# Loading each part of the up weights behind two chunks in place of one

### What is the reference?

```python
for l in range(DEPTH):
    h = rmsnorm(x, pre_mix_norm[l])
    q_r, k_r, v_r, g_r, q_s, k_s, v_s, gate_r, gate_s = jnp.split(h @ w_in[l], SPLIT_IDX, axis=-1)
    ret = silu(g_r) * retention_chunkwise(q_r, k_r, v_r)      # 4 heads, chunks of 128
    swa = swa_gqa_sinks(q_s, k_s, v_s, sinks[l])              # 8 heads, window of 128
    merged = sigmoid(gate_r) * (ret @ w_ret_out[l]) + sigmoid(gate_s) * (swa @ w_swa_out[l])
    x = x + rmsnorm(merged @ w_out[l], post_mix_norm[l])
    h = rmsnorm(x, pre_mlp_norm[l])
    u = jnp.square(jax.nn.relu(h @ w_up[l]))                  # 1024 x 4096
    x = x + rmsnorm(u @ w_down[l], post_mlp_norm[l])
```

### What does the change do?

The four transfers of a part (two values of j, two of i) were all issued in the even chunk. Now the two of j = 0 are issued in the even chunk and the two of j = 1 in the odd chunk that follows, at the same place of the order. Part 0, loaded ahead of the loop, is still loaded whole. Waits, buffers, bytes and the number of transfers stay as they are.

```diff
-    def part_load(e, s, t):
+    def part_load(e, s, t, jj=(0, 1)):
 
         if s < 16:
             q, hf = divmod(s, 2)
-            for j in range(2):
+            for j in jj:
                 for i in range(2):
                     e.dma_start(out=t[:, 2 * j + i, :].rearrange("p (k f) -> p k f", k=2),
                                  in_=w_up_d[j * 512 + hf * 256:j * 512 + hf * 256 + 256,
...
-            if c % 2 == 0 and c // 2 + 1 < NSF:
-                part_load(sp, c // 2 + 1, win[(c // 2 + 1) % 2])
+            if c // 2 + 1 < NSF:
+                part_load(sp, c // 2 + 1, win[(c // 2 + 1) % 2], (c % 2,))
```

### Where does the old version spend its time?

The page is one execution under the profiler, slowest core; times in us unless marked ns, Lnnn a source line. Parts: engine busy times, 40 slices in busy tenths (PEclk is TensorE's granted clock), DMA queues, the critical chain, the costliest instruction groups (busy, mean ns, idle before and its releaser), DMA issues.

```text
span 2001.2 us, 49713 instructions; the slowest of 8 cores (1991.5 to 2001.2 us)
## 1 busy us (share of the span) xinstructions
PE 1940.2 (97%) x16428; PEld 1366.1 (68%) x16428; DVE 1182.2 (59%) x2283; ACT 838.6 (42%) x1820; POOL 786.3 (39%) x1008
## 2 busy tenths in 40 slices
PE   6998999999999999999999999999999999999997
PEld 3556667677777787787877878888888744444443
DVE  4875777777777634444443455666665555555553
ACT  4544555555555423233232336666666511111111
POOL 3403544444442245455522223666663222222221
PEclk9999999999999999999999999999999999999999
DMA  9959898988878996988446547566666874444441
GB/s 173 203 101 164 198 207 196 206 200 199 189 190 157 168 244 171 249 210 205 143 139 170 115 159 242 169 185 185 188 187 197 276 276 169 170 178 169 169 178 64
DMA packets 343578, 368.00 MB, mean 184 GB/s; under 512 B 214816, under 2 KB 269216, under 8 KB 338464
## 3 DMA queue, kind: packets, MB, share of 16 engines
q1 hardware_dynamic: 323712, 324.96, 59.2%
q0 software_dynamic: 15296, 22.55, 8.0%
q10 hardware_dynamic: 4320, 17.30, 2.6%
HBM read 210.87 MB, written 125.83 MB: 168 GB/s over the span
## 4 chain that ended last, share of the span: by engine, by line
PE 81%; DMA 6%; DVE 4%; issue 4%; ACT 3%; SPq 1%; POOL 0%; DVEq 0%; ACTq 0%; POOLq 0%
PE bank L1895 19%; PE bank L1556 12%; PE bank L1217 11%; PE bank L601 10%; PE bank L1210 8%; PE bank L595 7%; PE bank L1272 5%; DMA PTs<-P 2%; PE bank L403 2%; PE bank L413 2%; DMA xb<-xprev 1%; DMA u_s<-uo 1%; DVE uf L1715 1%; ACT P L824 1%; PE bank L720 1%
## 5 line engine op out<-in xcount | busy, mean ns | idle before, releaser
L1556 PE MATMUL bank<-hb,wu 128*128 128x256 bf16 x2560 | 303.7, 272 | 10.7 <-DVE hb L1680 4.6
L1895 PE MATMUL bank<-wv,uc 128*128 128x512 bf16 x1280 | 281.5, 379 | 0.3 <-issue 0.3
L1556 PEld LDWEIGHTS bank<-hb,wu 128*128 128x128 bf16 x2560 | 246.5, 98 | 49.1 <-issue 18.9
L601 PE MATMUL bank<-winA,xT 128*128 128x512 bf16 (+1 forms) x1288 | 247.7, 347 | 1.3 <-issue 1.3
L1217 PE MATMUL bank<-xTg,wg 128*128 128x256 bf16 x2048 | 235.3, 273 | 0.0
L1895 PEld LDWEIGHTS bank<-wv,uc 128*128 128x128 bf16 x1280 | 125.2, 98 | 151.5 <-issue 0.7
L1217 PEld LDWEIGHTS bank<-xTg,wg 128*128 128x128 bf16 x2048 | 200.6, 98 | 27.2
L595 PE MATMUL bank<-xT,winA 128*128 128x128 bf16 x3336 | 202.4, 219 | 1.7 <-DMA xT<-xs 1.7
L595 PEld LDWEIGHTS bank<-xT,winA 128*128 128x128 bf16 x3336 | 189.2, 98 | 9.1 <-issue 1.8
L601 PEld LDWEIGHTS bank<-winA,xT 128*128 128x128 bf16 x1288 | 114.0, 98 | 109.2 <-issue 3.0
L1419 POOL TENSOR_TENSOR mT<-t,t 128x512 bf16<-128x512 f32 x64 | 81.2, 1269 | 193.9 <-DVE t L1378 193.9
(11 more groups left out here) (139 smaller groups left out, 3272.1 us busy)
## 6 DMA issues: line engine op xcount, KB each, us to landing
uT<-u_s SPq DMA_DIRECT2D x16, 2048.0 KB, 8.9
u_s<-uo SPq DMA_DIRECT2D x104, 256.0 KB, 3.4
xin<-x SPq DMA_DIRECT2D x32, 512.0 KB, 5.6
xres<-x SPq DMA_DIRECT2D x32, 512.0 KB, 5.6
out<-xres SPq DMA_DIRECT2D x32, 512.0 KB, 3.7
cx<-out SPq DMA_DIRECT2D x16, 1024.0 KB, 4.9
out<-cx SPq DMA_DIRECT2D x32, 512.0 KB, 2.9
wv<-wv_s SPq DMA_DIRECT2D x14, 1024.0 KB, 9.6
```

The source lines that it names most:

```text
L601: ins = pe.matmul(bank[b][:, off:off + n], lhsT=xT[c % 3][:, k, :], rhs=winA[:, k, c0:c0 + n], start=(k == 0), stop=(k == 7))
L1556: ins = pe.matmul(bank[b][:, t * 256:(t + 1) * 256], lhsT=wu[q][:, p - 1, k, t * 128:(t + 1) * 128], rhs=rhs(k), start=(first and t == 0 a ...
L1895: ins = pe.matmul(bank[b][:], lhsT=lhs(k // 2, k % 2), rhs=wv[p][k // 8][:, k % 8, :], start=(first and k == 0), stop=(k == 15), skip_grou ...
```

### How long did it take before?

| what | value |
|---|---|
| median of the runs | 2001.54 us |
| the profiled execution, its span (slowest core) | 2001.2 us |
| spans of the 8 cores | 1991.5 to 2001.2 us |
| granted TensorE clock, mean of each core | 0.995 to 0.998 |
| TensorE busy in the span | 1940.2 us (97%) |
| TensorE busy from 160 to 590 us (most of the first stage) | 417.59 of 430.00 us |
| DMA busy share from 160 to 590 us | 0.89, at 197 GB/s |
| bytes moved over the span | 368.00 MB |
| GpSimd's first read of a part, in the even chunk that starts at 244.96 us on TensorE | starts at 242.53 us |
| `win<-w_up` from issue to landing, median | 6.6 to 6.8 us |

### What was expected?

The prediction took TensorE to bound the first stage. From 2001.5 us it took off 1 us of waits and added 1.75 us for the burst: about 2002 us, within 1995 to 2009, 84% for within 0.5%.

### Faster or slower?

The kernel needs nearly the same time, 0.29% more.

| | before | after |
|---|---|---|
| median of 11 runs each | 2002.3 us | 2007.78 us |
| ratio, 95% interval | | 1.0029 [1.0018, 1.004] |
| profiled execution, span of the slowest core | 2001.2 us | 2011.3 us |
| spans of the 8 cores | 1991.5 to 2001.2 us | 1995.2 to 2011.3 us |

The change made the kernel 0.3% slower, about 5.8 us by the ratio. The profiled execution after is 3.5 us over the median of the runs, so its span overstates the loss.

The account below looks back on a forecast made before the run.

Parts of the forecast that it names:

- Nothing to win behind chunk 16, and little ahead of it: First stage: TensorE is busy throughout from chunk 16; earlier, its 5.7 us of waits for `PTs` mostly stay, 1 us back.
- 512 KB more in the odd chunk take 1.4 us of transfer: Odd chunk, already storing 896 KB from 235.70 us: the moved 512 KB take about 1.4 us at 340 to 390 GB/s.
- That burst reaches past the transposes of P of the next even chunk, and costs TensorE 1.75 us: Transposes at 241.07 us: a quarter of a microsecond on TensorE in about 7 even chunks before chunk 16, 1.75 us.
- GpSimd's read of the part comes late enough: Later half of the load: issued at about 231.6 us, lands at about 238.2, ahead of GpSimd's read at 242.53.
- From chunk 16 on the slack absorbs it: First stage from chunk 16 on: the slack in `PTs` absorbs the odd chunk's longer burst, so no cost there.
- Slower by 17 us if the burst's delay reaches TensorE in all pairs: Strongest way to slower: transposes held up 1.4 us in all 12 pairs, 2018 us; slower by over 0.5% given 8%.

### Why the prediction's time held and its reason did not

The forecast was 2002 us, range 1995 to 2009, with no change over 0.5% as the likeliest; measured were 2007.78 us, 0.29% slower, with 2002.3 us for the kernel before. The main cause of the 5.8 us is the wait of GpSimd for the store of the previous part: the half load that was moved into the odd chunk stands ahead of that store on SyncE's queue, the store (896 KB, the sums of a part) lands 6.8 instead of 5.6 us after its issue, and GpSimd's first sum of the next part, which may not overwrite the single buffer, starts late. GpSimd lost 7.8 us so on the mean of the cores, against 0.3 us before, and the first stage from chunk 1 to chunk 26 took 417.2 us against 410.6. With a second buffer for the first two sums, and the load split as changed, the stage took 410.0 us. So the time lay within the range, but the small cost that the prediction had counted and the one that was paid have different causes. That the real one stayed inside the range was luck, as the prediction had no term for it.

- Nothing to win behind chunk 16, and little ahead of it, because the even chunk's load is in before the transposes of P: right. With the second half of each load left out altogether the stage was 0.4 us shorter; the prediction had counted 1 us.
- 512 KB more in the odd chunk take 1.4 us of transfer: right in size. The store landed 1.2 us later.
- That burst reaches past the transposes of P of the next even chunk, and costs TensorE 1.75 us: the step that failed. It had the right delay but put it on the wrong customer. In chunks 1 to 26 TensorE waited for the transposes in no even chunk, on any core; the first to feel the delay was the part's store, the last transfer of the burst, and the prediction never asked who waits for it. The term was 1.75 us, and the loss measured in the stage is 6.6 us.
- GpSimd's read of the part comes late enough: right for the load, but only half the question. The load landed in time. The same sum has a second wait, for the store of the part before. The trace of before had it: the store issued at 235.70 us landed at 241.06, and GpSimd's sum began at 242.53. That left 1.5 us there; with the mean landing of 5.6 us it is 1.2 us, as much as the change then took.
- From chunk 16 on the slack absorbs it: nearly right. Chunks 20 and 22, 16.05 and 16.09 us long before, averaged 16.8 and 16.4 us after; no other chunk from 16 to 25 grew by over 0.2 us.
- Slower by 17 us if the burst's delay reaches TensorE in all pairs: not so with 512 KB moved. That the size came close to what moving twice the bytes did is chance, as it came another way. With the whole load moved into the odd chunk the kernel took 2030.37 us, ratio 1.0127, and the stage 20.2 us more; with the second buffer added to that, ratio 1.0008 and no loss in the stage.

What isn't settled: of TensorE's added waits after the change only half, 2.7 us on the mean, are for `ret`, the direct consequence of GpSimd's delay. The other 3.0 us are for the transposes of P in the odd chunks. They go too when GpSimd no longer waits (5.7 to 3.1 us), so they follow from its delay. In one pair of core 3 the chain of waits shows how: the late `ret` makes TensorE late, `P` and the transposes of the odd chunk come late with it, and TensorE waits 2.09 us for them. Whether this holds in the other pairs was not followed; with the store issued ahead of the half load, GpSimd didn't wait, and chunk 11 still kept 0.8 us of such a wait. The loss was small while the slack was used up only in part of the chunks: on the 8 cores GpSimd waited for the store in 54 of 96 even chunks with half the load moved, and in 92 with the whole of it.

### What carries over to other kernels?

When a transfer is moved on a queue, look at each transfer behind it and at who waits for its landing: here it was not the moved load but the store behind it, with 1.2 us of slack, that passed the delay on. Equal bytes per chunk are no aim in themselves; the even chunk was relieved of 512 KB and nothing came back. Two remedies worked here: to issue the store of a single buffer as soon as its data are ready (ahead of the half load: 5.2 of 6.6 us of the stage came back), and to give a second buffer to just the part that is overwritten first, here 2 KB of 7 per partition (all of it came back).

### What did the runs show of the hardware that was not expected?

A wait of TensorE can cost more than itself. On the slowest core of the changed kernel TensorE idled 2.76 us for the transposes until 370.95 us, and then ran at a lower clock; timeline, core 3:

```profile
370.95 1.04 PE L720 MATMUL bank<-vs,PTs 128*128 128x65 bf16 x16 [2.76 <-DMA PTs<-P]
...
372.64 4.29 PE L601 MATMUL bank<-winA,xT 128*128 128x512 bf16 x16
```

The 16 matmuls of line 601 took 4.29 us where they take 3.62 at full clock, those of line 720 1.04 for 0.65. The windows of the same core give the granted clock (the third number from the end) as 0.66 in that stretch, and 1.00 before and behind it:

```profile
360.00:370.00 10.00, 8.20 (x94) 5.96 (x91) 6.38 (x16) 6.72 (x20) 5.15 (x9) 1.00 0.80 90
370.00:375.00 5.00, 4.05 (x28) 2.42 (x29) 2.60 (x9) 0.00 (x0) 0.06 (x1) 0.66 1.12 350
375.00:385.00 10.00, 10.00 (x150) 8.51 (x149) 7.99 (x21) 7.07 (x21) 3.86 (x4) 1.00 0.77 155
```

0.66 as the mean of 5 us is 3.4 us at half clock (1.2 GHz) in a stretch otherwise at full clock (2.4 GHz), a loss of 1.7 us on top of the wait. It happened once more on that core with the wait of 2.09 us that ended at 441.71 us, and once on core 2, with a wait of 2.01 us; on none of the 8 cores of the kernel before, whose longest wait for the transposes in that time was 1.5 us, did the clock fall between 185 and 600 us. Not every such wait is followed by it: in the changed kernel core 7 waited 2.30 us until 367.07, core 1 2.13 us and core 0 2.08 us, and the granted clock there stayed 1.00 (2.4 GHz). The two falls on core 3 are part of why this core's span, 2011.3 us, is the longest.
